# VectorE's order in the expert stage: tokens of a three-pass block weighed and split ahead of the low halves of weights

**Trace summary.** The page is one execution under the profiler, slowest core; times in us unless marked ns, Lnnn a source line. Parts: engine busy times, 40 slices in busy tenths (PEclk is TensorE's granted clock), DMA queues, the critical chain, the costliest instruction groups (busy, mean ns, idle before and its releaser), DMA issues.

```text
span 1423.6 us, 14872 instructions
## 1 busy us (share of the span) xinstructions
PE 1273.8 (89%) x5499; PEld 849.3 (60%) x5499; DVE 735.8 (52%) x988; ACT 477.5 (34%) x649; POOL 398.1 (28%) x489
## 2 busy tenths in 40 slices
PE   4999998999699998999996499999999999999990
PEld 4444447777488765888885356666545656455540
DVE  5699999738433233244535746555215553045513
ACT  3200021334422343334332035544224443144413
POOL 6087869999000000000000002322112222122210
PEclk8999997999899999999997599999999999999995
DMA  9000410332330130001016777999999999899936
GB/s 308 37 1 0 148 59 1 104 104 89 113 143 1 66 128 0 30 30 60 30 48 257 282 276 278 386 393 391 400 355 373 398 394 402 319 355 401 385 134 254
DMA packets 68234, 282.37 MB, mean 198 GB/s; under 512 B 12320, under 2 KB 20592, under 8 KB 43584
## 3 DMA queue, kind: packets, MB, share of 16 engines
q1 hardware_dynamic: 56256, 259.82, 46.9%
q0 software_dynamic: 8384, 17.21, 5.0%
q10 hardware_dynamic: 3520, 4.36, 0.8%
HBM read 260.91 MB, written 29.88 MB: 204 GB/s over the span
## 4 chain that ended last, share of the span: by engine, by line
PE 74%; DVE 13%; ACT 5%; issue 3%; DMA 3%; SPq 1%; POOL 0%; ACTq 0%; POOLq 0%; DVEq 0%
PE bank L690 11%; PE bank L692 11%; PE bank L691 11%; PE bank L560 6%; DVE raw_lo L1698 6%; PE bank L943 5%; PE bank L514 5%; PE bank L646 4%; PE bank L914 4%; PE bank L570 4%; PE bank L907 3%; PE bank L734 2%; PE bank L770 2%; ACT whi L1636 2%; PE bank L783 1%
## 5 line engine op out<-in xcount | busy, mean ns | idle before, releaser
L1698 DVE TENSOR_TENSOR raw_lo<-raw,whi 128x2048 fp32r<-128x2048 f32 x78 | 175.2, 2288 | 121.3 <-ACT whi L1636 121.1
L1296 POOL DMA_INDIRECT h_rows<-yb,rows_of_block x34 | 54.9, 1616 | 430.0 <-ACT yb L1616 430.0
L1695 DVE SCALAR_TENSOR_TENSOR yT<-conv_in,taps,yT 128x1024 f32<-128x1024 f32 x120 | 165.6, 1380 | 4.4
L1636 ACT ACTIVATE whi<-raw 128x2048 fp32r<-128x2048 f32 x78 | 144.5, 1905 | 4.9 <-DMA raw<-moe_w 4.9
L914 PE MATMUL bank<-raw,xw 128*64 128x512 f32 x576 | 130.8, 596 | 0.0
L1695 DVE SCALAR_TENSOR_TENSOR hid<-hid,gate_of_row,bank 64x512 f32<-64x512 f32 (+1 forms) x34 | 25.1, 740 | 181.1 <-PE bank L692 94.7
L560 PE MATMUL bank<-xT,slab 128*128 128x512 f32 x256 | 113.1, 605 | 1.5 <-ACTq L1389 1.5
L690 PE MATMUL bank<-whi,xw_hi 128*128 128x512 f32 x208 | 91.5, 440 | 24.3 <-DVE xw_lo L1698 24.3
L1290 POOL DMA_INDIRECT xg<-xn_rows,rows_of_block x34 | 74.8, 2201 | 95.3 <-DVE rows_of_block L1692 65.9
L1270 POOL MEMSET upper<- 128x128 f32 x1 | 0.2, 206 | 344.1 <-PE bank L692 344.1
L692 PE MATMUL bank<-whi,xw_lo 128*128 128x512 f32 x208 | 88.4, 425 | 0.0
(11 more groups left out here) (331 smaller groups left out, 2580.7 us busy)
## 6 DMA issues: line engine op xcount, KB each, us to landing
raw<-moe_w SPq DMA_DIRECT2D x192, 1024.0 KB, 17.1
h<-x SPq DMA_DIRECT2D x16, 512.0 KB, 6.9
slab<-w_in SPq DMA_DIRECT2D x3, 2048.0 KB, 14.1
slab<-xk_w SPq DMA_DIRECT2D x2, 2048.0 KB, 10.2
slab<-xv_w SPq DMA_DIRECT2D x2, 2048.0 KB, 10.0
slab<-w_out SPq DMA_DIRECT2D x2, 2048.0 KB, 8.6
w_rows<-xq_w SPq DMA_DIRECT2D x8, 512.0 KB, 3.5
h_rows<-h SPq DMA_DIRECT2D x8, 512.0 KB, 2.8
```

What stands on the lines that cost most here:

```text
L1636: nc.scalar.activation(whi[to % NHIGH][:], raw[piece % NRAW][:], ACT.Copy)\
L1695: return V.scalar_tensor_tensor(out=out, in0=a, scalar=s, in1=b, op0=op0, op1=op1)
L1698: return V.tensor_tensor(out, a, b, op)
```

**Timings so far.**

| | before |
|---|---|
| median of 3 runs | 1428.15 us (1420.92 to 1428.37) |
| profiled execution: its own time, span | 1425.3 us, 1423.6 us |
| TensorE (PE) busy | 1273.8 us, 89% of the span |
| VectorE (DVE) busy | 735.8 us, 52% |
| ScalarE (ACT) busy | 477.5 us, 34% |
| chain that ended last | PE 74%, DVE 13%, ACT 5%, issue 3%, DMA 3% |
| mean rate to and from memory | 198 GB/s over the span |

**Reference program.**

```python
def hierarchical_moe(h, wg, bg, we, be, w1, w3, w2):
    ...
    def expert_block(args):
        xblk, e = args
        hid = jax.nn.silu(xblk @ w1[e]) * (xblk @ w3[e])
        return hid @ w2[e]
    yb = lax.map(expert_block, (xb, block_expert))
    y = yb.reshape(cap, d) * slot_gate[:, None].astype(yb.dtype)
    out = jnp.zeros((t + 1, d), y.dtype).at[slot_tok].add(y)[:t]
```

**Modification.** VectorE's program, where the next block is a three-pass one, takes the weighing of its tokens (xprod) first, then one of the two low halves of its first weights, then the low part of the tokens (xw_lo), then the other low half, and only then the gate product of the current block (hid). For other blocks the order stays.

```diff
-            def weights_low(of):
-                for n in of:
-                    i, what = steps[n]
-                    for part in step_parts[what]:
-                        piece, to = piece_no[i, part] % NRAW, high_no[i, part]
-                        dve.wait_ge(table_hi_ready, WHI0 + to + 1)
-                        tt(raw_lo[piece][:], raw[piece][:], whi[to % NHIGH][:].bitcast(F32), ALU.subtract)\
-                            .then_inc(table_lo_ready, 1)
+            def weights_low(of, parts=slice(0, None)):
+                for i, part in [(steps[n][0], part) for n in of for part in step_parts[steps[n][1]]][parts]:
+                    piece, to = piece_no[i, part] % NRAW, high_no[i, part]
+                    dve.wait_ge(table_hi_ready, WHI0 + to + 1)
+                    tt(raw_lo[piece][:], raw[piece][:], whi[to % NHIGH][:].bitcast(F32), ALU.subtract)\
+                        .then_inc(table_lo_ready, 1)
...
             for i in range(NP_):
                 if i > 0:
                     hidden_low(i - 1)
-                weights_low(parted_behind[i, "up_a"])
                 if i + 1 < NP_ and split[i + 1]:
                     weigh_tokens(i + 1)
+                    weights_low(parted_behind[i, "up_a"], slice(0, 1))
+                    tokens_low(i + 1)
+                    weights_low(parted_behind[i, "up_a"], slice(1, None))
+                else:
+                    weights_low(parted_behind[i, "up_a"])
                 gate_up(i)
-                if i + 1 < NP_:
-                    if split[i + 1]:
-                        tokens_low(i + 1)
-                    else:
-                        weigh_tokens(i + 1)
+                if i + 1 < NP_ and not split[i + 1]:
+                    weigh_tokens(i + 1)
                 weights_low(parted_behind[i, "up_b"])
```

**Outcome.** The kernel needs nearly the same time, 0.33% less.

| | before | after |
|---|---|---|
| median of 8 runs each | 1423.86 us | 1418.97 us |
| ratio after / before | | 0.9967 (95%: 0.9952 to 0.9982) |
| profiled execution: span | 1423.6 us | 1417.6 us |
| TensorE busy, 815 to 1390 us of the trace | 547.0 us | 538.9 us |
| TensorE's waits in the same stretch | 25.4 us | 26.9 us |

The kernel is 0.33% faster, 4.9 us by the medians.

A forecast was written before the change was run, and what follows sets the result against it. The prediction took TensorE to bound the expert stage, with recurring waits for VectorE's xw_lo. Its terms, 24 us of waits plus 20 us of clock minus 9 us for transfers, gave 35 us, so 1393 us, range 1382 to 1408.

The forecast's parts named there:

- VectorE's order makes TensorE wait: Before three-pass blocks, TensorE waits for VectorE's late xw_lo; reordering removes these 12 waits, 24.3 us in total.
- The clock (20 us): Behind these waits the granted clock dips to 0.50, costing 1.6 us each; losing the dips at 13 blocks gains about 20 us.
- Terms one and two: In the expert stage: 24.3 us of TensorE's waits for xw_lo, and about 20 us of low clock behind them, both saved.
- the third term: Weights' transfers: faster blocks ask for 440 GB/s, above 421 of a good stretch; buffers absorb part, 9 us given back.
- the later gate product: At the current block's end: hid comes about 2 us later, still ahead of its use behind the 24 products.
- The way to the other side that was named: Transfers without slack return every saved microsecond as ScalarE's waits: 1428 or 1432 us; within half a per cent 0.05, slower 0.02.

**Why the forecast of 1393 us was too low.**

**The main cause of the outcome: the DMA engines were already at their sustained rate, and took most of the gain back.** Before the change they were busy without a pause from 905 to 975 us and moved 393 GB/s; with the change TensorE worked through that stretch without any idle time, and they moved 391 GB/s. The waits moved from xw_lo (24.3 us before) to weights that came late and what hangs on them (19.2 us after). When 98 of the later loads brought only an eighth of their bytes (106 MB of weights in place of 192 MB, with old weights left in the rest of the buffers), the changed kernel took 1389.4 us instead of 1419.0, while the old order with the same short loads took 1421.4 instead of 1423.9. In the traces the new order with short loads reached the last turn of hidden rows 33.1 us ahead of the kernel before; with all loads it was 6.8 us, so 26.3 us were given back. Whether the DMA engines or the memory behind them sets the rate, no run here separates.

**VectorE's order makes TensorE wait: held.** The forecast had xw_lo end 1.4 us before TensorE is free, and the wait of 1.9 us go wholly. In the trace xw_lo ends 1.4 us ahead of TensorE's next product (954.6 against 956.0), and TensorE no longer waits for xw_lo anywhere. Not all of the 24.3 us were VectorE's to give, though: with the gate product ahead of xw_lo, 2.5 us of the wait for xw_lo at block 1 are left, as ScalarE's xw_hi waits there for the last product of block 0 (3.6 us), and no down product stands behind it to cover the time.

**The clock (20 us): the size held, the place not everywhere.** The forecast took a dip of 1.6 us for each of 13 blocks. Before, the granted clock was 0.50, that is 1.2 of 2.4 GHz, behind each of the ten waits of 1.9 to 2.2 us and behind the 2.8 us at block 1; behind the wait of 1.65 us it stayed at 1.00, and block 2 had no wait, so there were 11 dips, not 13. Summed from the tokens of block 1 to the last turn of hidden rows, one minus the clock is 18.8 us before, and nothing in the run with short loads and the gate product ahead of xw_lo. In the stretches where the waits went, a three-pass block gained 3.8 us rather than 1.9. But the new waits of up to 6.3 us have dips of their own: from 868 to 1376 us, one minus the clock, summed over slices of 4 us, is 17.2 us before and 10.2 us after. The Trainium skill's page "TensorE: Matmul & The Clock Gate", section "HAM oscillation — how this bites in real kernels", tells of a kernel that starts each tile at the low clock because it waits for DMA ahead of it; the trace agrees, with 0.50 from 1015.5 to 1022 us, where TensorE waited for late weights from 1013.1 to 1019.4 us.

**Terms one and two together, 24.3 us of waits and 20 us of clock: about the right size for the trace that they were read from, some 9 us too high for the time.** With short loads, and the gate product moved ahead of xw_lo, the stage took 42.5 us less than before in its profiled execution (515.7 against 558.2 us), and 35.8 us less than the old order with the same short loads (551.5 us), whose trace has three dips of the clock fewer. By the medians that kernel is 34.5 us faster than the kernel before (1386.8 against 1421.3 us, measured side by side). The forecast also counted from 1428.15 us, the median of three runs, where eight gave 1423.9; from that level the same sum would have been 1389 us, so it is by luck that the forecast came 4 us nearer to the measured time.

**The step that failed is the third term, 9 us given back by the transfers.** It set the ceiling at 421 GB/s, from one good stretch of 6 us, and guessed that the eighteen buffers take up part. The profile before held a better ceiling: a stretch of 110 us in which the engines are never idle and move 395 GB/s is a measurement of what they can sustain with this mix of 1 MB weights and gathered tokens. From it, as an estimate: the stage from 885 to 1345 us ran at 379 GB/s before, and 460 x 379 / 395 = 441 us is the least it can take, so TensorE can win about 19 us there, whatever it does (26 us by the 402 GB/s of the best stretch of 35 us, 1290 to 1325). Between the turns of blocks 2 and 30 the changed kernel won 19.6 us, and with the gate product ahead of xw_lo 19.1 us. Measured in place of 9 us: 26.3 us given back, from the positions of the last turn of hidden rows with full and with short loads (6.8 and 33.1 us ahead of before). The Trainium skill's page "DMA: Bandwidth & Descriptors", section "Bandwidth", has 425 GB/s for one transfer of 16 MB with the pair's other core idle. By that, the ceiling would have been 425; the traces here reach it only in slices of a few microseconds, and over 70 us the rate was 391 to 393, so the measurement decides.

**What the forecast left out: blocks 1 and 2.** It called the later gate product harmless, as it had time until the hidden rows are turned. That is so where the block before has 64 rows. At blocks 1 and 2 the block before has 128 rows, its gate product reads a bank that TensorE is to write, and the program waits for it ahead of the block's first product, so TensorE waited 6.6 us there where 2.8 us had been for xw_lo, and ran part of block 1 at the low clock behind a wait of 5.4 us (8.1 us from its first product to the next turn, 7.2 before). With the old order restored for these two blocks alone the kernel took 1413.4 us, and with the gate product ahead of xw_lo everywhere 1412.0 us, where the change as it was made took 1419.0 us.

In the traces the parts add up, at the last turn of hidden rows: 36.8 us ahead of before with the gate product moved and short loads, less 3.7 us for the late gate product, less 26.3 us for the transfers, leaves the 6.8 us of the changed kernel.

**The way to the other side that was named, transfers with no slack and every microsecond given back, was nearly what happened**: 26.3 of 33.1 us came back. All outcomes that are not over half a per cent faster had a chance of 0.07. The forecast saw the mechanism and priced it too low.

**What to carry to other kernels.**

When a long stretch shows the DMA engines busy without a pause, its mean rate is close to the ceiling (391 to 402 GB/s here), and bytes over that rate bound the time before any engine's waits are added up; a peak over a few microseconds is no ceiling. A growing time from issue to landing (15.8 us for loads from 870 to 905 us, 29.9 us from 1010 to 1045 us in the kernel before; 8.5 and 6.5 us for the 1 MB loads of the same order with 106 MB of weights) is a sign that loads are behind even where no engine waits for them yet. When an operation is moved back in an in-order program, look up every semaphore that it raises, also for the special blocks at the start of a plan: here it freed a bank as well as making the data.

**What the runs showed of the hardware.**

- A clock of 0.50 followed all ten waits of 1.9 to 2.2 us in the kernel before, and not the one of 1.65 us. With the old order and 106 MB of weights the waits were the same (24.3 us in all), yet only seven of the ten were followed by a dip, and TensorE's busy time was 543.0 instead of 547.0 us. What decides it is open.
- Two kinds of transfer ran at different rates in one stretch: from 905 to 975 us before, the weights had 24.81 MB in 86.8% of the engines' time (408 GB/s of it), the tokens' rows 2.64 MB in 14.9% (253 GB/s).
- Loading 45% fewer bytes of weights without changing anything else changed the time of the kernel before by nothing measurable (1421.4 us, ratio 0.9994), although its DMA engines had shown a busy share of 1.02: a resource can be full and still not be what bounds.
